# Rows and row sums of the residual made inside the output projection of a one-layer hybrid trunk

## Chip, cores, metric

The kernel runs on one core of one Trainium2 chip. The metric is the device time of one execution in microseconds (us). Before the change the median of three runs is 2054.77 us (2052.63 to 2055.07).

## What is computed

One decoder layer over 1024 tokens of width 1024, all in float32. Cut to what matters here, the reference does:

```python
mixed = concat([rw_out, sb_out, pool_out], axis=-1)      # three token mixers, 1024 columns
x = x + gt_m * (mixed @ w_out[l])                        # output projection, residual: "x1"
h = rms_norm(x) * (1.0 + sc_f) + sh_f                    # rms_norm: x * rsqrt(mean(x*x, -1) + eps)
ffn = moe_ffn(h, w_router[l], b_router[l], ...)          # 64 experts, 6 per token, and a shared one
x = x + gt_f * ffn
return rms_norm(x) * g_final
```

So x1 is needed twice: with its mean square per token for the normalised input `h` of the router and the experts, and as rows (one token per row) in a DRAM buffer on which the experts' results are added.

## The kernel before, in words

Everything stands transposed in SBUF: 128 partitions are channels, 8 blocks `k` of them make the width of 1024, and the 1024 tokens lie along the free dimension. `hT` and `mixT` are two such arrays (128 x 8 x 1024), `xT` a third. The kernel is a row of blocks, each with one instruction list per engine; a block ends when every engine has finished its list, and only then does the next one start. Within a block engines wait on counters, one per engine (`To`, `Vo`, `So`, `Po` for TensorE, VectorE, ScalarE, GpSimd in the block of the output projection; `Tq`, `Vq`, `Sq`, `Pq` in the next, the routing block). `at("name")` is the count that stands for a named step. Each engine works through its list in order, so an instruction that waits holds all behind it.

The block of the output projection (from line 1295):

- TensorE makes 16 groups of products, `o0` to `o15` (L1357): group `n` gives block `j = n // 2` of output channels for half `h = n % 2` of the tokens, out of 8 products with 128 x 128 weights and 512 moving columns, into bank `n % 4`. The first four groups run interleaved over the weights as these arrive (L1361 to L1371); from n = 4 each group is closed by itself, and waits until VectorE has emptied its bank (L1373).
- VectorE adds each group, times the gate `gt_m`, to `xT` (L1439, step `x1_n`).
- ScalarE squares a finished channel block of 1024 tokens into one of two buffers (L1409, `sq_j`), and TensorE sums squares over the channels with a 128 x 128 array of ones as weights, two products of 512 columns per block (L1341, `sum_j`, into banks 5 and 6), which leaves the sum of a token in all 128 partitions. `sum0` to `sum4` are issued between the groups of products (L1377), `sum5` to `sum7` after the last.
- Then ScalarE takes the root (L1412) and VectorE the reciprocal (L1444) of 2 x (128 x 512) values: `rstd`.
- Then the rows: 64 transposes of 128 x 128 on TensorE (L1388), four to a bank, 16 groups `row_{i}{half}`, each copied by ScalarE into `mixT` (L1417) with the reference's order of channels (a step of 8 elements, 32 bytes, between neighbours), and SyncE writes each of the 8 finished blocks of 128 tokens to DRAM (L1322, 512 KB each, buffer `ffn_rows`). These copies reuse `mixT`, which the products read, so they can't start before `o15`.

The routing block begins with VectorE's scaling of `xT` by `rstd` into `hT` (L1714, 8 operations), ScalarE's shift (L1667), and the router's scores on TensorE (L1571), each channel block as soon as it is there. Transposes of `hT` into rows, copied by ScalarE (L1679) and stored by SyncE (L1516) follow, then the shared expert's products (L1599), which TensorE runs while VectorE works out the routing. In this block SyncE first waits for all eight x1 stores (L1512, counter `x1_saved`), then loads `w_sh_down` (L1513), then stores the rows of h one after the other. ScalarE's copy of the gate (L1682) and VectorE's first product for the shared expert (L1773) wait for `x1_saved` too, since `mixT` is used again.

Of the kernel before, what the change touches and what calls it, by code (L numbers as in the profile page):

```python
# [21 lines left out]
ALU = mybir.AluOpType  # L22
# [53 lines left out]
def build(nc, ins, out, known, stop=None, dump=None):  # L76
# [1218 lines left out]
    with ExitStack() as s:  # L1295
        wo, *sq, zrow = carve([DK * D, T, T, D])
# [5 lines left out]
        x1rows = [mixT[:, i, :] for i in range(TT)]  # L1302
# [4 lines left out]
        def _(sp):  # L1307
# [30 lines left out]
        def sums(pe, t, j):  # L1338
            pe.wait_ge(So.sem, So.at(f"sq{j}"))
            for h in range(NH):  # L1340
                last = nc.tensor.matmul(bank[5 + h][:], ones[:], sq[j % 2][:, h * HALF:(h + 1) * HALF],  # L1341
                                        start=(j == 0), stop=(j == DK - 1))
            t(last, f"sum{j}")

        @block.tensor
        def _(pe):
# [35 lines left out]
            pe.wait_ge(Vo.sem, Vo.at(f"x1_{2 * DK - 1}"))  # L1382
            for n in range(2 * TT):
                i, half = divmod(n, 2)
                if n >= 4:
                    pe.wait_ge(So.sem, So.at(f"row{(n - 4) // 2}{half}"))
                for q in range(4):
                    last = nc.tensor.transpose(bank[n % 4][:, q * P:(q + 1) * P],  # L1388
                                               xT[:, 4 * half + q, i * P:(i + 1) * P], ident[:])
                t(last, f"row{i}{half}")  # L1390

        @block.scalar
        def _(act):
# [16 lines left out]
            act.wait_ge(To.sem, To.at(f"sum{DK - 1}"))  # L1410
            for h in range(NH):
                a(nc.scalar.activation(rstd[:, h * HALF:(h + 1) * HALF], bank[5 + h][:], ACT.Sqrt, scale=1.0 / D,  # L1412
                                       bias=eps_rms[:]), f"rms{h}")
            for i in range(TT):
                for half in range(2):
                    act.wait_ge(To.sem, To.at(f"row{i}{half}"))
                    a(nc.scalar.activation(x1rows[i].rearrange("t (p j) -> t j p", j=DK)[:, 4 * half:4 * half + 4, :],  # L1417
                                           bank[(2 * i + half) % 4][:].rearrange("t (j p) -> t j p", j=4), ACT.Copy),
                      f"row{i}{half}")

        @block.vector
        def _(dve):
# [18 lines left out]
            for h in range(NH):  # L1441
                c_ = slice(h * HALF, (h + 1) * HALF)
                dve.wait_ge(So.sem, So.at(f"rms{h}"))
                v(nc.vector.reciprocal(rstd[:, c_], rstd[:, c_]))  # L1444
# [838 lines left out]
```

## Time and profile before

| | |
|---|---|
| median of 3 runs | 2054.77 us |
| profiled execution | 2052.92 us, of which span 2051.2 us |
| TensorE (PE) busy | 1866.9 us, 91% |
| VectorE (DVE), ScalarE (ACT), GpSimd (POOL) busy | 795.6, 849.4, 374.8 us |
| granted TensorE clock, mean | 0.956 |
| block of the output projection | about 880 to 1027 us of the span |
| routing block | 1027 to 1155 us, then the experts |

Busy shares are means over stages that are bound by different engines, so the stage in question has to be read by itself. In a timeline row the columns are: start (us), length (us), engine, source line, operation, output<-input, shapes, count of instructions merged in the row, and in brackets how long the engine idled ahead of it and which instruction ended that. Each float32 product or weight load of the program shows as two records, a transpose as one. PEclk is the granted share of the full clock: 1.00 is 2.4 GHz, 0.50 is 1.2 GHz.

### The profile page before, as it was taken

Reading aid. Unit: us, or ns where it says so; the run is one execution under the profiler, and the core shown is the slowest. Engines: PE = TensorE matmul, PEld = TensorE weight load, DVE = VectorE, ACT = ScalarE, POOL = GpSimd, SP = SyncE. Lnnn points to the kernel's source line nnn. Section 1 sums busy time; section 2 is a strip of 40 time slices with the busy share of each in tenths; the row PEclk is TensorE's granted clock in tenths of the full one; section 3 lists DMA queues with packets and bytes.
Section 4 is the critical chain, followed back from the end, with each engine's and each line's share of the span. In section 5 each row is a group of like instructions: output and inputs, shape, how many; then the busy total and the mean of one; then the engine's idle time right before and its main releaser. Section 6 shows DMA issues by size and latency. Waiting matters only on the chain. (4 is left out here: it accounts for less than half of the span.)

```text
span 2051.2 us, 38759 instructions
## 1 busy us (share of the span) xinstructions
PE 1866.9 (91%) x12344; PEld 926.3 (45%) x12345; DVE 795.6 (39%) x1390; ACT 849.4 (41%) x1117; POOL 374.8 (18%) x556
## 2 busy tenths in 40 slices
PE   6989898989988988999888879999999999999990
PEld 4434343356567656666544433333333333333330
DVE  6852525636545554520177212222222222222224
ACT  3352535314323423410350245555555555555552
POOL 0030303101101111100021312222222222222220
PEclk8999999979999999999999989999999999999995
DMA  9800100200100100060130549999999999999947
GB/s 384 313 21 0 31 0 0 65 0 2 34 2 3 34 1 3 3 242 0 66 119 21 226 149 290 316 334 338 339 333 334 354 366 343 334 327 334 333 113 260
DMA packets 112546, 346.96 MB, mean 169 GB/s; under 512 B 15040, under 2 KB 36928, under 8 KB 109888
## 3 DMA queue, kind: packets, MB, share of 16 engines
q1 hardware_dynamic: 91072, 282.13, 37.1%
q0 software_dynamic: 19584, 60.31, 12.4%
q10 hardware_dynamic: 1792, 3.17, 0.4%
q8 instruction: 65, 1.06, 0.2%
q14 instruction: 33, 0.27, 0.0%
HBM read 298.92 MB, written 57.67 MB: 174 GB/s over the span
## 5 line engine op out<-in xcount | busy, mean ns | idle before, releaser
L2067 PE MATMUL bank<-hT,ex_xT 128*64 128x512 f32 x1056 | 469.1, 597 | 13.6 <-DVE ex_xT L2168 13.6
L2069 PE MATMUL bank<-ex_wgu,ex_xT 128*64 x1056 | 469.1, 597 | 0.0
L2102 ACT ACTIVATE hT<-ex_wgu 128x2048 f32 x134 | 255.2, 1906 | 60.1 <-DVEq L2162 60.1
L2067 PEld LDWEIGHTS bank<-hT,ex_xT 128*64 128x64 f32 x1056 | 139.8, 137 | 285.4 <-issue 277.6
L2082 PE MATMUL bank<-hT,ex_hidT 128*64 128x512 f32 x536 | 246.0, 602 | 2.8 <-ACT hT L2107 2.8
L2085 PE MATMUL bank<-ex_wd,ex_hidT 128*64 x536 | 246.1, 602 | 0.0
L2176 DVE TENSOR_TENSOR ex_sig<-ex_sig,bank 128x256 f32<-128x256 f32 x66 | 27.8, 421 | 477.4 <-ACT ex_sig L2136 477.4
L2136 ACT ACTIVATE ex_sig<-bank 128x256 f32<-128x256 f32 x66 | 25.3, 384 | 314.1 <-PE bank L2069 314.1
L2069 PEld LDWEIGHTS bank<-ex_wgu,ex_xT 128*64 128x64 f32 x1056 | 139.6, 137 | 0.0
L2107 ACT ACTIVATE hT<-ex_wd 128x2048 f32 x66 | 126.0, 1909 | 0.0
L2082 PEld LDWEIGHTS bank<-hT,ex_hidT 128*64 128x64 f32 x536 | 68.3, 137 | 125.8 <-issue 117.8
L1357 PE MATMUL bank<-mixed,ex_wgu 128*128 128x512 f32 x256 | 112.9, 600 | 2.2 <-DMA ex_wgu<-in_w_out 2.2
L2017 POOL DMA_INDIRECT ffn_rows<-mixed,ex_tok_out x34 | 54.3, 1598 | 307.9 <-DVE mixed L2189 298.9
L2017 POOL DMA_INDIRECT ffn_rows<-hT,ex_tok_out x33 | 52.7, 1596 | 271.4 <-DVE hT L2189 252.9
L1357 PEld LDWEIGHTS bank<-mixed,ex_wgu 128*128 128x128 f32 x256 | 80.4, 314 | 34.3 <-DMA ex_wgu<-in_w_out 3.1
L2189 DVE SCALAR_TENSOR_TENSOR mixed<-bank,ex_wt,mixed 128x512 f32<-128x512 f32 x68 | 51.0, 751 | 71.6 <-PE bank L2085 70.6
L652 PE MATMUL bank<-sb_sp,sb_negle 128*128 128x512 f32 (+3 forms) x144 | 68.0, 557 | 9.0 <-DVE sb_sp L586 8.8
L2189 DVE SCALAR_TENSOR_TENSOR hT<-bank,ex_wt,mixed 128x512 f32<-128x512 f32 x66 | 49.5, 751 | 62.6 <-PE bank L2085 60.7
L479 POOL TENSOR_TENSOR sb_run<-sb_sp,ones 128x128 f32<-128x128 f32 x42 | 19.5, 464 | 276.2 <-DVE sb_sp L586 234.0
L2085 PEld LDWEIGHTS bank<-ex_wd,ex_hidT 128*64 128x64 f32 x536 | 68.3, 137 | 0.1
L594 DVE TENSOR_SCALAR sb_zc<-bank 128x512 f32<-128x512 f32 (+3 forms) x72 | 39.6, 553 | 71.5 <-PE bank L642 71.5
L2040 PEld LDWEIGHTS bank<-ident,mixed 128*128 128x128 f32 x400 | 48.5, 194 | 40.6 <-issue 40.6
(505 smaller groups left out, 3185.2 us busy)
## 6 DMA issues: line engine op xcount, KB each, us to landing
ex_wgu<-in_w_exp_gu SPq DMA_DIRECT2D x64, 2048.0 KB, 9.5
ex_wd<-in_w_exp_down_rows SPq DMA_DIRECT2D x64, 1024.0 KB, 9.5
ada_late<-in_w_ada SPq DMA_DIRECT2D x8, 2048.0 KB, 7.7
wada<-in_w_ada SPq DMA_DIRECT2D x8, 1024.0 KB, 10.7
ex_wgu<-ffn_rows SPq DMA_DIRECT2D x16, 512.0 KB, 9.4
h_rows<-ex_wgu SPq DMA_DIRECT2D x9, 512.0 KB, 2.6
mixed<-in_x SPq DMA_DIRECT2D x8, 512.0 KB, 7.5
x_transposed<-hT SPq DMA_DIRECT2D x1, 4096.0 KB, 17.6
```

The source lines that it names most:

```text
L594: v(nc.vector.tensor_scalar(zc[st % 2][:, lo:hi], bank[st % 4][:, lo:hi], 30.0, None, ALU.min), f"zc{st}")
L652: last = nc.tensor.matmul(bank[st % 4][:, lo:hi], negge[:], spl[st % 4][:, lo:hi], start=False, stop=True, skip_group_check=True)
L1357: return nc.tensor.matmul(bank[n % 4][:], wo[:, k, j::DK], mixT[:, k, h * HALF:(h + 1) * HALF], start=(k == KORDER[0]), stop=(k == KORDER[ ...
L2017: pool.indirect_dma_start(accd, bass.IndirectOffsetOnAxis(ap=tok_out[q % 2][:], axis=0), y[q3 % 2][:], None, compute_op=ALU.add).then_inc( ...
L2040: last = nc.tensor.transpose(bank[k // 4][:, (k % 4) * P:(k % 4 + 1) * P], xb[q][:, k::DK], ident[:])
L2067: nc.tensor.matmul(bank[2 + q % 2][HB:P, :], xbT[q % 2][:, k, HB:P], b_gu[:, k * GU:(k + 1) * GU], start=(k == 0), stop=(k == DK - 1))
L2069: last = nc.tensor.matmul(bank[2 + q % 2][0:HB, :], xbT[q % 2][:, k, 0:HB], wgu[:, bass.ds(slot, 1), k, :].rearrange("p b n -> p (b n)"), ...
L2082: nc.tensor.matmul(bank[6 + h][HB:P, :], hidT[:, k, HB:P], b_down[:, k * D + h * HALF:k * D + (h + 1) * HALF], start=(k == 0), stop=(k == ...
L2085: last = nc.tensor.matmul(bank[6 + h][0:HB, :], hidT[:, k, 0:HB], wd[:, bass.ds(slot, 1), k, h * HALF:(h + 1) * HALF] .rearrange("p b n -> ...
L2102: nc.scalar.activation(b_gu[:, h * KH * GU:(h + 1) * KH * GU], wgu[:, bass.ds(slot, 1), h * KH:(h + 1) * KH, :].rearrange("p b k n -> p (b ...
L2107: nc.scalar.activation(b_down, wd[:, bass.ds(slot, 1), :, :].rearrange("p b k n -> p (b k n)"), ACT.Copy)\
L2189: nc.vector.scalar_tensor_tensor(out=y[q1 % 2][:, hc], in0=bank[6 + h][:], scalar=wt[q1][:], in1=gate[:, hc], op0=ALU.mult, op1=ALU.mult)\
```

## The change

The rows of channel block `j` (8 transposes in two groups of four, banks 4 and 7) are issued between the groups of products, `rows(0)` ahead of group 4, `rows(1)` to `rows(5)` ahead of groups 5, 7, 9, 11 and 13, `rows(6)` after group 15 and `rows(7)` at the very end. They are copied into `hT`, which is free in this block, by ScalarE right after the square of their block; the last of them, and the second half of `rstd`, is copied by VectorE. In the routing block and after it `hT` and `mixT` change roles throughout (`hF = mixT` now holds h; a renaming in some 20 lines, left out below). VectorE adds the squares of blocks 0 to 6 into one array (`add_j`, 128 x 1024). TensorE then sums over channels with squares as weights and one column of ones moving, 8 products of one column for that array and 8 for the squares of block 7, so that sums stand as 8 columns of 128 tokens. Root and reciprocal are taken of 128 x 8 values, and 8 products with a broadcast column as weights and the identity moving spread them over all partitions. The eight stores of x1 rows move to the head of SyncE's list in the routing block.

```diff
-        x1rows = [mixT[:, i, :] for i in range(TT)]
+        x1rows = [hT[:, 4 * g:4 * g + 4, :].rearrange("t i (p j) -> t j i p", j=DK) for g in range(2)]
+        rcol = at_ctx(s, "op_rcol", [P, TT])
@@ sync
-            for i in range(TT):
-                sp.wait_ge(So.sem, So.at(f"row{i}1"))
-                sp.dma_start(accd[i * P:(i + 1) * P, :], x1rows[i]).then_inc(x1_saved, 16)
@@
         def sums(pe, t, j):
-            pe.wait_ge(So.sem, So.at(f"sq{j}"))
-            for h in range(NH):
-                last = nc.tensor.matmul(bank[5 + h][:], ones[:], sq[j % 2][:, h * HALF:(h + 1) * HALF],
-                                        start=(j == 0), stop=(j == DK - 1))
+            for i in range(TT):
+                last = nc.tensor.matmul(bank[5][:, i:i + 1], squares[j][:, i * P:(i + 1) * P], ones[:, 0:1],
+                                        start=(j == 0 and i == 0), stop=(j == 1), skip_group_check=True)
             t(last, f"sum{j}")
+        def rows(pe, t, j):
+            pe.wait_ge(Vo.sem, Vo.at(f"x1_{2 * j + 1}"))
+            for g, b in enumerate((4, 7)):
+                if j >= 1:
+                    pe.wait_ge(So.sem, So.at(f"row{j - 1}{g}"))
+                for q in range(4):
+                    i = 4 * g + q
+                    last = nc.tensor.transpose(bank[b][:, q * P:(q + 1) * P], xT[:, j, i * P:(i + 1) * P], ident[:])
+                t(last, f"row{j}{g}")
@@ tensor
             for n in range(4, 2 * DK):
                 pe.wait_ge(Vo.sem, Vo.at(f"x1_{n - 4}"))
+                if n == 4:
+                    rows(pe, t, 0)
+                if n % 2 and n < 2 * DK - 1:
+                    rows(pe, t, n // 2 - 1)
                 for k in KORDER:
                     last = product(n, k)
                 t(last, f"o{n}")
-                if n % 2:
-                    sums(pe, t, n // 2 - 2)
-            sums(pe, t, DK - 2)
-            sums(pe, t, DK - 1)
-            ... (the 64 transposes of L1383 to L1390)
+            rows(pe, t, DK - 2)
+            pe.wait_ge(Vo.sem, Vo.at(f"add{DK - 2}"))
+            sums(pe, t, 0)
+            pe.wait_ge(So.sem, So.at(f"sq{DK - 1}"))
+            sums(pe, t, 1)
+            pe.wait_ge(Vo.sem, Vo.at("rstd"))
+            for g, b in enumerate((6, 0)):
+                for q in range(4):
+                    last = nc.tensor.matmul(bank[b][:, q * P:(q + 1) * P], rcol[:, 4 * g + q:4 * g + q + 1].to_broadcast([P, P]),
+                                            ident[:], start=True, stop=True)
+                t(last, f"rstd{g}")
+            rows(pe, t, DK - 1)
@@ scalar
+            def row_copies(j):
+                for g, b in enumerate((4, 7)):
+                    act.wait_ge(To.sem, To.at(f"row{j}{g}"))
+                    a(A(x1rows[g][:, j], bank[b][:].rearrange("t (i p) -> t i p", p=P), ACT.Copy), f"row{j}{g}")
             for j in range(DK):
                 act.wait_ge(Vo.sem, Vo.at(f"x1_{2 * j + 1}"))
-                if j >= 2:
-                    act.wait_ge(To.sem, To.at(f"sum{j - 2}"))
-                a(nc.scalar.activation(sq[j % 2][:], xT[:, j, :], ACT.Square), f"sq{j}")
+                if j >= 3:
+                    act.wait_ge(Vo.sem, Vo.at(f"add{j - 2}"))
+                a(nc.scalar.activation(sq[j % 2] if j else sqsum, xT[:, j, :], ACT.Square), f"sq{j}")
+                if j < DK - 2:
+                    row_copies(j)
+            act.wait_ge(To.sem, To.at("sum1"))
+            a(A(rcol[:], bank[5][:, 0:TT], ACT.Sqrt, scale=1.0 / D, bias=eps_rms[:]), "rms")
+            row_copies(DK - 2)
+            act.wait_ge(To.sem, To.at("rstd0"))
+            a(A(rstd[:, 0:HALF], bank[6][:], ACT.Copy))
+            act.wait_ge(To.sem, To.at(f"row{DK - 1}0"))
+            a(A(x1rows[0][:, DK - 1], bank[4][:].rearrange("t (i p) -> t i p", p=P), ACT.Copy))
@@ vector
+                if n >= 5 and n % 2:
+                    dve.wait_ge(So.sem, So.at(f"sq{j - 1}"))
+                    v(nc.vector.tensor_tensor(sqsum, sqsum, sq[(j - 1) % 2], ALU.add), f"add{j - 1}")
                 dve.wait_ge(To.sem, To.at(f"o{n}"))
                 ... (x1_n, as before)
+            dve.wait_ge(So.sem, So.at("rms"))
+            v(nc.vector.reciprocal(rcol[:], rcol[:]), "rstd")
+            dve.wait_ge(To.sem, To.at("rstd1"))
+            v(nc.vector.tensor_copy(rstd[:, HALF:T], bank[0][:]))
+            dve.wait_ge(To.sem, To.at(f"row{DK - 1}1"))
+            v(nc.vector.tensor_copy(x1rows[1][:, DK - 1], bank[7][:].rearrange("t (i p) -> t i p", p=P)))
@@ routing block, sync
+            for i in range(TT):
+                sp.dma_start(accd[i * P:(i + 1) * P, :], hT[:, i, :]).then_inc(x1_saved, 16)
             sp.wait_ge(x1_saved, 16 * TT)
```

## Rows read from the trace of the kernel before

**Rows 1.** Timeline of TensorE, end of the output projection and start of routing.

```profile
1004.53 5.31 PE L1341 MATMUL bank<-ex_wgu,ones 128*128 128x512 f32 x12
1009.68 1.91 PE L1388 MATMUL bank<-ident,ex_wd 128*128 128x128 f32 x16
...
1029.51 16.64 PE L1571 MATMUL bank<-hT,wr 128*64 128x512 f32 x32 [6.43 <-ACT hT L1667]
```

**Rows 2.** Timeline of ScalarE over the same stretch and into routing.

```profile
1006.51 1.06 ACT L1409 ACTIVATE ex_wgu<-ex_wd 128x1024 f32<-128x1024 f32 x1 [14.39 <-PE bank L1341]
1009.88 1.27 ACT L1412 ACTIVATE op_rstd<-bank,eps_rms 128x512 f32<-128x512 f32 x2 [2.32 <-PE bank L1341]
1011.04 15.00 ACT L1417 ACTIVATE mixed<-bank 128x512 f32<-128x512 f32 x16
...
1047.92 15.13 ACT L1679 ACTIVATE ex_wgu<-bank 128x512 f32<-128x512 f32 x16
```

**Rows 3.** Timeline of VectorE over the same stretch.

```profile
1004.73 0.75 DVE L1439 SCALAR_TENSOR_TENSOR ex_wd<-bank,mod,ex_wd 128x512 f32<-128x512 f32 x1 [6.12 <-PE bank L1357]
1010.60 6.56 DVE L1444 RECIPROCAL op_rstd<-op_rstd 128x512 f32<-128x512 f32 x2 [5.12 <-ACT op_rstd L1412]
1026.89 10.53 DVE L1714 SCALAR_TENSOR_TENSOR hT<-ex_wd,mod,op_rstd 128x1024 f32<-128x1024 f32 x8 [9.73 <-PEq L1295]
...
1084.86 0.20 DVE L1770 RECIPROCAL rt_wsum<-rt_wsum 128x8 f32<-128x8 f32 x1
```

**Rows 4.** Timeline of TensorE: one in-loop pair of sums, and a later spreading by identity.

```profile
973.63 1.88 PE L1341 MATMUL bank<-ex_wgu,ones 128*128 128x512 f32 x4
...
1060.32 2.08 PE L1591 MATMUL bank<-ident,mod 128*128 128x128 f32 x16 [0.28 <-ACT ex_wgu L1679]
```

**Rows 5.** Weight loads by line and shape: busy us, mean ns of one | idle before.

```profile
L1357 PEld LDWEIGHTS bank<-mixed,ex_wgu 128*128 128x128 f32 x256 | 80.4, 314 | 34.3 <-DMA ex_wgu<-in_w_out 3.1 <-issue 3.0
L215 PEld LDWEIGHTS bank<-ones,ada_late_sum 128*128 128x128 f32 x64 | 15.4, 334 | 0.4 <-issue 0.2
L1591 PEld LDWEIGHTS bank<-ident,mod 128*128 128x128 f32 x16 | 1.9, 189 | 0.5 <-ACT ex_wgu L1679 0.5
```

**Rows 6.** Timeline of TensorE: the one-column products of L215.

```profile
428.96 15.14 PE L215 MATMUL bank<-ones,ada_late_sum 128*128 128x1 f32 x64
```

**Rows 7.** Single lines: instructions, ns minimum/median/maximum, first and last start.

```profile
L2227 ACT ACTIVATE fi_ss<-fi_ss,eps_rms x8: 294/294/295, 2024.7 to 2044.3; 128x1 f32<-128x1 f32 x8
L1690 ACT ACTIVATE op_rstd<-bank x4: 597/597/597, 1069.3 to 1124.5; 128x512 f32<-128x512 f32 x4
L1417 ACT ACTIVATE mixed<-bank x16: 1091/1146/1163, 1011.0 to 1024.9; 128x512 f32<-128x512 f32 x16
L345 DVE COPY hT<-bank x8: 691/691/692, 5.5 to 15.2; 128x512 f32<-128x512 f32 x8
```

**Rows 8.** Stretches: length, PE, PEld, DVE, ACT, POOL busy (count), PEclk, DMA share, GB/s.

```profile
434.00:435.00 1.00, 1.00 (x6) 1.00 (x6) 0.00 (x0) 0.59 (x1) 0.00 (x0) 0.62 0.00 0
1020.00:1023.00 3.00, 2.18 (x15) 1.31 (x13) 0.00 (x0) 3.00 (x4) 0.00 (x0) 1.00 0.69 276
1024.00:1025.00 1.00, 0.00 (x0) 0.00 (x0) 0.00 (x0) 1.00 (x3) 0.00 (x0) 0.88 0.50 201
1034.00:1035.00 1.00, 1.00 (x3) 0.27 (x2) 0.96 (x2) 0.83 (x2) 0.00 (x0) 0.51 0.00 0
1035.00:1036.00 1.00, 1.00 (x3) 0.28 (x2) 1.00 (x1) 0.97 (x1) 0.00 (x0) 1.00 0.00 0
```

**Rows 9.** Timeline of SyncE's queue: its DMA issues.

```profile
1028.68 0.38 SPq L1513 DMA_DIRECT2D mixed<-in_w_sh_down  x1
1050.00 13.39 SPq L1516 DMA_DIRECT2D h_rows<-ex_wgu  x8
```

**Rows 10.** DMA issues: queue, count, KB each, median us from issue to landing.

```profile
x_transposed<-hT SPq DMA_DIRECT2D x1, 4096.0 KB, 17.6
mixed<-in_w_sh_down SPq DMA_DIRECT2D x1, 1024.0 KB, 4.9
```

More of the change, by code:

```diff
@@ L1295, in build @@
     with ExitStack() as s:
-        wo, *sq, zrow = carve([DK * D, T, T, D])
+        wo, *sq, sqsum, zrow = carve([DK * D, T, T, T, D])
+        squares = [sqsum, sq[(DK - 1) % 2]]
         wo = wo.rearrange("p (k n) -> p k n", k=DK)
@@ L1440, in _ @@
                                                  in1=xT[:, j, c_], op0=ALU.mult, op1=ALU.add), f"x1_{n}")
[L1441 to L1444, printed above, removed]
+            dve.wait_ge(So.sem, So.at("rms"))
[4 more added lines that the diff above has]
+            v(nc.vector.tensor_copy(x1rows[1][:, DK - 1], bank[7][:].rearrange("t (i p) -> t i p", p=P)))
         for x in (To, Vo, So, Po, Ty, Vy, Sy, Py):
@@ L1449, in build @@
         return
-    actT, wd = mixT[:, 0:FK, :], mixT[:, FK:2 * FK, :]
+    hF = mixT
+    actT, wd = hT[:, 0:FK, :], hT[:, FK:2 * FK, :]
     with ExitStack() as s:
         gsig = [rstd[:, b * HALF:(b + 1) * HALF] for b in range(2)]
-        gate = mixT[:, 2 * FK, :]
+        gate = hT[:, 2 * FK, :]
         *trows, oh6, sc, sel, g8, tmp, M, Mrun, rank = carve([D] * 4 + [TOPK * TT * NE] + 5 * [TT * NE] + [(TT + 1) * NE, TT * NE])
@@ L1464, in build @@
         half2 = at_ctx(s, "rt_half2", [P, 6])
-        place1 = [mixT[:, 6 + b, :].rearrange("t (i p) -> t i p", p=P) for b in range(2)]
+        place1 = [hT[:, 6 + b, :].rearrange("t (i p) -> t i p", p=P) for b in range(2)]
         block1 = [at_ctx(s, f"rt_block_onehot{b}", [P, TT, 2, NB]) for b in range(2)]
@@ L1570, in _ @@
                 for h in range(NH):
-                    last = nc.tensor.matmul(bank[h][0:NE, :], wr[:, k, :], hT[:, k, h * HALF:(h + 1) * HALF],
+                    last = nc.tensor.matmul(bank[h][0:NE, :], wr[:, k, :], hF[:, k, h * HALF:(h + 1) * HALF],
                                             start=(k == 0), stop=(k == DK - 1))
@@ L1585, in _ @@
                     last = nc.tensor.transpose(bank[4 + n % 4][:, q * P:(q + 1) * P],
-                                               hT[:, 4 * half + q, i * P:(i + 1) * P], ident[:])
+                                               hF[:, 4 * half + q, i * P:(i + 1) * P], ident[:])
                 t(last, f"half{n}")
@@ L1599, in gate_up @@
                     last = nc.tensor.matmul(bank[n % 4][:], (wu if x else wg)[:, k, fk * P:(fk + 1) * P],
-                                            hT[:, k, h * HALF:(h + 1) * HALF], start=(k == 0), stop=(k == DK - 1))
+                                            hF[:, k, h * HALF:(h + 1) * HALF], start=(k == 0), stop=(k == DK - 1))
                 t(last, f"gu{n}")
@@ L1713, in _ @@
             for k in range(DK):
-                v(stt(out=hT[:, k, :], in0=xT[:, k, :], scalar=mod[:, SC_F, k:k + 1], in1=rstd[:],
+                v(stt(out=hF[:, k, :], in0=xT[:, k, :], scalar=mod[:, SC_F, k:k + 1], in1=rstd[:],
                       op0=ALU.mult, op1=ALU.mult), f"scaled{k}")
@@ L1901, in build @@
         wgu, wd = ring_gu, ring_d
-        b_gu = hT[:, 0:4, :].rearrange("p k t -> p (k t)")
-        b_down = hT[:, 4:6, :].rearrange("p k t -> p (k t)")
-        xb = [hT[:, 7, :], mixT[:, 2 * FK + 1, :], mixT[:, 2 * FK + 2, :], mixT[:, 2 * FK + 3, :]]
+        b_gu = hF[:, 0:4, :].rearrange("p k t -> p (k t)")
+        b_down = hF[:, 4:6, :].rearrange("p k t -> p (k t)")
+        xb = [hF[:, 7, :], hT[:, 2 * FK + 1, :], hT[:, 2 * FK + 2, :], hT[:, 2 * FK + 3, :]]
         xbT = [at_ctx(s, f"ex_xT{b}", [P, DK, P]) for b in range(2)]
```

22 lines of the change are left out of this document (2 added, 20 removed).

## The prediction

> **What bounds the kernel now.** I read the timelines of the three engines at the end of the output projection first, then durations of single lines, weight loads, the clock in short stretches, and the DMA issues. The mean busy share (TensorE 91%) says nothing here: the question is what happens between the last product group and the next block. VectorE's last addition x1_15 starts at 1004.73, the moment group o15 is there; the routing block's first VectorE operation starts at 1026.89 [rows 3]. These 22.16 us are one chain. TensorE still has six pairs of sum records, 5.31 us [rows 1]; the root begins at 1009.88 [rows 2]; then ScalarE copies 16 row groups back to back for 15.00 us, to 1026.04 [rows 2]. The transposes only feed it: the first 16 take 1.91 us [rows 1], and from then on a bank must be emptied first. VectorE's reciprocal of 2 x 512 values, 6.56 us [rows 3], ends at 1017.2, well beside the copies; after it VectorE idles 9.73 us. So ScalarE's copies set the end of the block, and nothing of them can be earlier, as the target is `mixT`. Then the block ends 0.85 us after the last copy, and TensorE starts the scores at 1029.51 [rows 1]. Everything behind waits for this, so a microsecond out of the chain is a microsecond of the kernel.
>
> Ahead of o15 the loop is bound by TensorE: each x1_n waits for its products (6.12 us idle) and each square for sums (14.39 us) [rows 2, 3]. There only TensorE's own instructions count.
>
> **The loop.** Removed: five pairs of sums. A further record costs (5.31 - 1.88) / 8 = 0.429 us [rows 1, 4], four make 1.72, five pairs 8.6 us. Added: six groups of 8 transposes at 1.91 / 16 = 0.12 us [rows 1], 0.96 each. After them the first product's weight load, 314 ns [rows 5], is no longer covered by a 512-column product; exposed it costs between nothing and 0.31 us per group, and I take 0.1. That is 6 x 1.06 = 6.4 us (5.8 to 7.6). Net gain 2.2 us (1.0 to 2.8). The rest hides under the 13.7 us of two product groups: ScalarE's square 1.06 and two copies of 1.15 [rows 2, 7] make 3.4; VectorE's two additions of 0.75 [rows 3] and one of 1024 columns, at most twice 0.75, make 3.0. No wait of `rows(j)` bites: the block's x1 is a product group old by then, and at n = 4, where it is not, x1_1 starts 0.75 us after x1_0 while TensorE still closes o2 and o3 (1.7 us). Were the cover gone, each pair of copies would show as 2.3 us.
>
> **The tail**, counted from the start of x1_15 (0; before, the next block starts at 22.16).
> - TensorE: rows(6) from -0.2 to 0.8. The 8 one-column products on the added squares are 16 records, bound by weight loads. Their weights are contiguous as in L1591, whose load is 189 ns [rows 5] and whose 16 records take 2.08 us [rows 4]: 2.1 us, to 2.9. x1_15 ends at 0.75 and the last square at 1.9 [rows 2, 3], so they are covered. The second eight: to 5.0. Bounds: L215's one-column products, with weights in steps of 32 bytes (334 ns), take 15.14 / 64 = 0.237 us a record [rows 5, 6], which would add 32 x 0.107 = 3.4 us; were they free, the square at 1.9 would be the limit, 3.1 us less.
> - ScalarE's root of 8 columns 0.29 [rows 7], VectorE's reciprocal 0.20 [rows 3], with 0.05 between engines: 5.6. The old 6.56 us reciprocal goes, but it was not on the chain.
> - TensorE spreads in two halves, as L1591: 1.04 each, at full clock 6.7 and 7.8. ScalarE meanwhile copies rows 6, which stand ready but are queued behind the root: 5.35 to 7.65; then half of `rstd`, 0.60 [rows 7], to 8.3. Nothing else waits in ScalarE's queue but the last row copy.
> - rows(7): two groups of 0.48, each waiting for its bank (ScalarE's 6.5 and 7.65): 8.2 and 8.7. ScalarE's copy to 9.4. VectorE's strided copy out of PSUM is in no row. Unstrided it is 0.69; ScalarE's goes from 0.60 unstrided to 1.15 strided [rows 7]; so 0.69 to 1.3, and I take 1.0: 9.7.
> - End of block: 0.85 us before, in which SyncE also had an issue of some 0.3 to make; now 0.5: 10.2. At full clock the tail thus gains 12.0 us.
>
> **The clock.** TensorE's granted clock was still 1.00 while the one-column stream of L215 began at 428.96, and fell within 434 to 435 (0.62) [rows 6, 8], 5.4 us on. In the tail such a stream begins at 0.8, which puts the fall at 6.2, inside the spreading. Products that stream 128 columns then take about twice as long: spreading ends at 7.2 and 9.3, the last transposes at 10.3 and 11.2, and the block at 11.2 + 1.0 + 0.5 = 12.7. I take this: gain 9.5 us. The scores begin at half clock anyway, before as after: 16.64 us [rows 1] for 32 records that need 32 x 0.429 + 0.16 = 13.9, with 0.51 in 1034 to 1035 and 1.00 after [rows 8]. If it stays up, 2.5 us here and up to 2.7 us there come on top.
>
> On transposes row and rule differ. In 1020 to 1023, after ten microseconds of transposes alone, the clock was 1.00 [rows 8]; it fell only in 1024 to 1025. The Trainium skill, "TensorE: Matmul & The Clock Gate", Part 4: PE-mode transpose, says that transposes do not count as work for the full clock. By the trace the sum stands; what the rule would do in the loop is a rival below.
>
> The Trainium skill, "SBUF — State Buffer" (its note on cachelines), says that a float32 access is free of penalty up to steps of 16 bytes. By it VectorE's copy with 32-byte steps would be at the upper end, 1.3 us, and the sum 0.3 us worse; the doubling of ScalarE's copy agrees.
>
> **What moves.** The eight x1 stores, 4 MB, now begin with the routing block R. One issue of 4 MB took 17.6 us to land [rows 10]; with eight issues `x1_saved` comes at R + 13 to R + 21, before at R + 1.8 [rows 9]. Behind that wait on SyncE stand the load of `w_sh_down` and all stores of h rows, the first at R + 23.1 [rows 9]. ScalarE's ninth row copy needs the first of these landed: R + 21.0 + 8 x 0.945 = R + 28.6 [rows 2]. `w_sh_down` itself takes 4.9 [rows 10] and is used by GpSimd 20 us later still. Cost nothing, margin some 2 to 8 us; beyond it each microsecond counts.
>
> **Sum.** 9.5 + 2.2 = 11.7 us. The profiled execution took 2052.92, so 2041.2; it lay 1.85 below the median, so against 2054.77 I forecast 2043.1 us.
>
> **Rivals.**
> - Main case, chance 0.73: gain 8 to 17 us, time 2038 to 2047. Its upper end is the clock that stays up and free weight loads.
> - Part of it is eaten, 0.15: one-column products at L215's pace at half clock (3.4 us and more, since nothing covers the second eight), or `x1_saved` beyond R + 22. Gain 4 to 8: 2047 to 2050.5. For it: no row shows contiguous one-column loads of 128 columns; against it, the 189 ns loads.
> - The rows don't leave the tail, 0.03: if ScalarE's copies lagged, all would still stand behind the root, 15.00 us. Against it: 3.4 us of work in 13.7. Time within 4 us of before.
> - Slower, 0.04: each of the six transpose groups in the loop costs the full clock. Returning to it took from 1029.51 to 1035 after the start of the scores [rows 1, 8], 5.5 us at half, 2.75 lost; six times that is 16.5, against 11.7 gained: 2059.6. It decides from five groups of six. This is the rule on transposes carried into the loop. Against it: 0.96 us of transposes between 13.7 of dense products, and the clock held through ten times as many.
> - More than 17 us, 0.05: loads overlapped beyond what L1591 shows and a warm start of the scores.
>
> **How the numbers follow.** A measurement of this kernel tells about 0.2%, 4.1 us, from no change. Faster 0.92, same 0.04, slower 0.04. The range 2036.5 to 2048.5 leaves out half of the eaten case, the far end of the last one, and both cases at or above the old time.
>
> **What would show it.** In the changed profile: the next block starts 12 to 13 us after x1_15 (10 if PEclk stays at 1.00 to the end); from one group o_n to the next but one 14.8 us where rows lie between, 15.45 before; ScalarE idle from 1.9 to 5.0 in the tail; one-column records spaced 0.13; reciprocal 0.2; in routing the same lengths as before up to the first h-row store, which still follows its copy. Wrong it would be if ScalarE's copies of blocks 0 to 5 stood behind the last product group, if PEclk fell within the loop, or if ScalarE or SyncE waited for x1 stores in routing.

## The result, and the profile after

The changed kernel takes 2041.81 us, the median of four runs (2041.11 to 2044.15); the kernel before took 2054.92 beside it (2052.63 to 2058.22). The ratio is 0.9935, with a 95% interval of 0.9920 to 0.9951. The forecast was 2043.1. The profiled execution took 2041.11 us, its span is 2039.4, its mean granted clock 0.955.

Three points cut the span: the start of x1_0, the start of x1_15, and the start R of the routing block (VectorE's first scaling).

| us | x1_0 to x1_15 (loop) | x1_15 to R (tail) | R to the end | span |
|---|---|---|---|---|
| before | 93.46 | 22.16 | 1024.31 | 2051.2 |
| after | 90.87 | 10.88 | 1025.04 | 2039.4 |
| difference | -2.59 | -11.28 | +0.73 | -11.8 |

The three stages add up to -13.14. The other 1.34 us stand ahead of x1_0 (911.27 before, 912.61 after), in work that no edit touches; the same changed kernel gave 914.12 there in another execution.

The loop first. Timeline of TensorE after the change (start, length, engine, line, operation, tiles, count, idle and releaser):

```profile
937.48 1.04 PE L1350 MATMUL bank<-ident,ex_wd 128*128 128x128 f32 x8
938.36 14.02 PE L1365 MATMUL bank<-mixed,ex_wgu 128*128 128x512 f32 x32
952.22 1.04 PE L1350 MATMUL bank<-ident,ex_wd 128*128 128x128 f32 x8
...
1003.28 1.04 PE L1350 MATMUL bank<-ident,ex_wd 128*128 128x128 f32 x8
1004.15 3.63 PE L1339 MATMUL bank<-ones,ex_wgu 128*128 128x1 f32 x32
1008.38 3.50 PE L1397 MATMUL bank<-ident,op_rcol 128*128 128x128 f32 x16 [0.59 <-DVE op_rcol L1460]
1011.67 1.27 PE L1350 MATMUL bank<-ident,ex_wd 128*128 128x128 f32 x8
1016.98 16.59 PE L1594 MATMUL bank<-mixed,wr 128*64 128x512 f32 x32 [4.04 <-ACT mixed L1690]
```

The first three rows are the pattern of the loop: 8 transposes, two groups of products (32 records), 8 transposes, with no idle time and 14.74 us from one to the next. The other rows answer to [rows 1]: where six pairs of sum records and the start of 64 transposes stood, there are 8 transposes, 32 one-column records at 0.11 us each, 16 records of spreading, and the last 8 transposes. The scores are as long as before (16.59 against 16.64).

Timeline of ScalarE over the tail, the rows that answer to [rows 2]:

```profile
1004.26 1.06 ACT L1425 ACTIVATE ex_wgu<-ex_wd 128x1024 f32<-128x1024 f32 x1 [12.68 <-DVE ex_wd L1457]
1007.82 0.27 ACT L1429 ACTIVATE op_rcol<-bank,eps_rms 128x8 f32<-128x8 f32 x1 [2.50 <-PE bank L1339]
1007.98 2.00 ACT L1419 ACTIVATE hT<-bank 128x512 f32<-128x512 f32 x2
1010.21 0.60 ACT L1432 ACTIVATE op_rstd<-bank 128x512 f32<-128x512 f32 x1 [0.22 <-PE bank L1397]
1012.53 1.08 ACT L1434 ACTIVATE hT<-bank 128x512 f32<-128x512 f32 x1 [1.73 <-PE bank L1350]
```

Timeline of VectorE, against [rows 3]:

```profile
1003.48 0.75 DVE L1457 SCALAR_TENSOR_TENSOR ex_wd<-bank,mod,ex_wd 128x512 f32<-128x512 f32 x1 [4.98 <-PE bank L1365]
1008.12 0.20 DVE L1460 RECIPROCAL op_rcol<-op_rcol 128x8 f32<-128x8 f32 x1 [3.89 <-ACT op_rcol L1429]
1011.91 0.69 DVE L1462 COPY op_rstd<-bank 128x512 f32<-128x512 f32 x1 [3.59 <-PE bank L1397]
1012.97 1.07 DVE L1464 COPY hT<-bank 128x512 f32<-128x512 f32 x1 [0.36 <-PE bank L1350]
1014.36 10.53 DVE L1737 SCALAR_TENSOR_TENSOR mixed<-ex_wd,mod,op_rstd 128x1024 f32<-128x1024 f32 x8 [0.32 <-PEq L1295]
```

The block of 15.00 us of copies is gone; ScalarE has 3.1 us of row copies left, with idle time between them. The chain runs over TensorE: one-column sums, root, reciprocal, spreading, transposes, VectorE's strided copy (1.07 us), and 0.32 us to the next block.

The clock, in short stretches (length, busy us and count of PE, PEld, DVE, ACT, POOL, then PEclk, DMA share, GB/s):

```profile
910.00:1003.00 93.00, 93.00 (x252) 68.60 (x252) 18.05 (x21) 19.52 (x19) 0.00 (x0) 1.00 0.04 16
1008.00:1009.00 1.00, 0.62 (x4) 0.63 (x5) 0.20 (x1) 1.00 (x3) 0.00 (x0) 0.86 0.00 0
1011.00:1012.00 1.00, 1.00 (x7) 1.00 (x6) 0.09 (x1) 0.00 (x0) 0.00 (x0) 0.50 0.00 0
1012.00:1013.00 1.00, 0.93 (x8) 0.69 (x6) 0.64 (x2) 0.47 (x1) 0.00 (x0) 0.94 0.00 0
1016.00:1022.00 6.00, 5.03 (x6) 1.44 (x7) 5.86 (x5) 5.31 (x5) 0.12 (x1) 0.50 1.02 404
```

It stays at 1.00 through the whole loop and falls within 1008 to 1009, some 0.3 us after the spreading began. It is still 0.50 in 1011 to 1012, so to the end of the spreading, and comes back only in the midst of the last transposes (0.94 in 1012 to 1013). When the scores begin it is at one half again. SyncE's queue, against [rows 9]:

```profile
1014.31 7.88 SPq L1534 DMA_DIRECT2D ffn_rows<-hT  x8
1026.46 0.38 SPq L1536 DMA_DIRECT2D hT<-in_w_sh_down  x1
1037.42 13.37 SPq L1539 DMA_DIRECT2D h_rows<-ex_wgu  x8
```

The load behind the wait for `x1_saved` is issued at R + 12.1, and the first h-row store at R + 23.06, where it was before (R + 23.1).

### The profile page after: what moved, and what is told of

Its sections match the earlier page's. It is cut to its first block and busy times, and to the rows that moved or that the text cites. A ratio compares the mean times of both kernels' runs of the same rounds, so it can differ in the third digit from the quotient of the medians.

```text
span 2039.4 us, 38804 instructions
## 1 busy us (share of the span) xinstructions
PE 1856.9 (91%) x12360; PEld 925.7 (45%) x12361; DVE 796.5 (39%) x1397; ACT 848.8 (42%) x1116; POOL 374.7 (18%) x556
## 3 DMA queue, kind: packets, MB, share of 16 engines
q8 instruction: 65, 1.06, 0.2%
## 5 line engine op out<-in xcount | busy, mean ns | idle before, releaser
L2090 PE MATMUL bank<-mixed,ex_xT 128*64 128x512 f32 x1056 | 470.2, 598 | 14.6 <-DVE ex_xT L2191 14.6
L2125 ACT ACTIVATE mixed<-ex_wgu 128x2048 f32 x134 | 255.3, 1906 | 59.1 <-DVEq L2185 59.1
L2090 PEld LDWEIGHTS bank<-mixed,ex_xT 128*64 128x64 f32 x1056 | 139.8, 137 | 287.5 <-issue 279.6
L2105 PE MATMUL bank<-mixed,ex_hidT 128*64 128x512 f32 x536 | 244.4, 598 | 2.7 <-ACT mixed L2130 2.7
L2040 POOL DMA_INDIRECT ffn_rows<-mixed,ex_tok_out x67 | 107.0, 1597 | 580.3 <-DVE mixed L2212 549.8
L2212 DVE SCALAR_TENSOR_TENSOR mixed<-bank,ex_wt,hT 128x512 f32<-128x512 f32 x134 | 100.7, 751 | 134.5 <-PE bank L2108 132.5
L2130 ACT ACTIVATE mixed<-ex_wd 128x2048 f32 x66 | 126.0, 1909 | 0.0
L2105 PEld LDWEIGHTS bank<-mixed,ex_hidT 128*64 128x64 f32 x536 | 67.9, 136 | 124.9 <-issue 117.0
L2063 PEld LDWEIGHTS bank<-ident,hT 128*128 128x128 f32 x400 | 48.5, 194 | 40.6 <-issue 40.6
L2051 POOL DMA_INDIRECT hT<-h_rows,ex_tok_in x49 | 51.8, 1057 | 41.7 <-POOL ex_wt L2048 41.7
## 6 DMA issues: line engine op xcount, KB each, us to landing
x_transposed<-hT SPq DMA_DIRECT2D x1, 4096.0 KB, 17.6
```

The lines of the kernel that those rows point to most:

```text
L2040: pool.indirect_dma_start(accd, bass.IndirectOffsetOnAxis(ap=tok_out[q % 2][:], axis=0), y[q3 % 2][:], None, compute_op=ALU.add).then_inc( ...
L2051: pool.indirect_dma_start(xb[q3], None, hpad, bass.IndirectOffsetOnAxis(ap=tok_in[q3][:], axis=0), bounds_check=T - 1, oob_is_err=False).t ...
L2063: last = nc.tensor.transpose(bank[k // 4][:, (k % 4) * P:(k % 4 + 1) * P], xb[q][:, k::DK], ident[:])
L2090: nc.tensor.matmul(bank[2 + q % 2][HB:P, :], xbT[q % 2][:, k, HB:P], b_gu[:, k * GU:(k + 1) * GU], start=(k == 0), stop=(k == DK - 1))
L2105: nc.tensor.matmul(bank[6 + h][HB:P, :], hidT[:, k, HB:P], b_down[:, k * D + h * HALF:k * D + (h + 1) * HALF], start=(k == 0), stop=(k == ...
L2125: nc.scalar.activation(b_gu[:, h * KH * GU:(h + 1) * KH * GU], wgu[:, bass.ds(slot, 1), h * KH:(h + 1) * KH, :].rearrange("p b k n -> p (b ...
```

## The experiments

### The two halves of the change

**Rows only** keeps the rows in the loop and the moved stores, and puts the old sums, root and reciprocal back:

```diff
@@ the changed kernel
-            for i in range(TT):
-                last = nc.tensor.matmul(bank[5][:, i:i + 1], squares[j][:, i * P:(i + 1) * P], ones[:, 0:1], ...)
+            pe.wait_ge(So.sem, So.at(f"sq{j}"))
+            for h in range(NH):
+                last = nc.tensor.matmul(bank[5 + h][:], ones[:], sq[j % 2][:, h * HALF:(h + 1) * HALF], ...)
@@ vector
+            for h in range(NH):
+                dve.wait_ge(So.sem, So.at(f"rms{h}"))
+                v(nc.vector.reciprocal(rstd[:, c_], rstd[:, c_]))
 ... (sums issued between and behind the groups, squares and root as before; no additions, no spreading; ScalarE makes both of the last row copies)
```

> The rows of x1 are made in the loop as in the change, but the squares are summed with the array of ones as before (two 512-column products a block) and the root and reciprocal are taken of 2 x 512 values. Theory (both halves are needed; TensorE's loop pays for the rows what the sums on columns give back): loop 6 x 0.87 = 5.2 us longer than before; tail from the start of x1_15 to the next block: sums 5 to 7 and rows 6 to 5.9, root to 7.6, reciprocal of 6.6 us to 13.7, block at 14.0 instead of 22.2. Net gain about 3 us: 2052, ratio 0.9985, next to nothing. Rival (moving ScalarE's 15 us of row copies off the chain is the gain, the sums are trimming): gain 10 us or more, 2045 or less.

Measured: 2053.34 us, ratio 0.9993 (0.9983 to 1.0002). Loop 99.45, tail 13.63. The timeline of VectorE shows what ends the tail:

```profile
1011.90 0.75 DVE L1450 SCALAR_TENSOR_TENSOR ex_wd<-bank,mod,ex_wd 128x512 f32<-128x512 f32 x1 [6.12 <-PE bank L1365]
1018.64 6.57 DVE L1455 RECIPROCAL op_rstd<-op_rstd 128x512 f32<-128x512 f32 x2 [5.99 <-ACT op_rstd L1425]
1025.53 5.25 DVE L1728 SCALAR_TENSOR_TENSOR mixed<-ex_wd,mod,op_rstd 128x1024 f32<-128x1024 f32 x4 [0.32 <-PEq L1295]
```

ScalarE's last copy ends at 1021.07, so the reciprocal of 2 x 512 values, which lay beside the copies before, is now the end of the chain. The loop pays 99.45 - 93.46 = 5.99 us for six groups of transposes (5.2 expected), the tail gives back 8.53: 2.54 net in the trace. For the whole kernel this gain is within the noise, as the interval of the ratio holds 1.

**Columns only** is the kernel before, with the squares added up, sums, root and reciprocal on columns, and the spreading; the 64 transposes and ScalarE's 16 copies stay behind the loop:

```diff
@@ the kernel before
-                if n % 2:
-                    sums(pe, t, n // 2 - 2)
-            sums(pe, t, DK - 2)
-            sums(pe, t, DK - 1)
+            pe.wait_ge(Vo.sem, Vo.at(f"add{DK - 2}"))
+            sums(pe, t, 0)
+            pe.wait_ge(So.sem, So.at(f"sq{DK - 1}"))
+            sums(pe, t, 1)
@@ before the fifth of the 16 groups of transposes
+                    ... (8 products with rcol as weights: the spreading)
```

> Sums on columns with additions on VectorE and root and reciprocal of 128 x 8 values as in the change; the rows stay where they were, after the last product, all copied by ScalarE into mixT and stored there. Theory: loop 8.6 us shorter than before; tail 21.3 to 22 us, since the root comes 1.3 us earlier but the copies stall 1 us while TensorE spreads rstd at half clock. Gain 9 us: 2046, ratio 0.9955. Rival (the rows make the gain): at most 3 us, 2052.

Measured: 2045.97 us, ratio 0.9961 (0.9950 to 0.9972). Loop 84.88, so the removed pairs were worth 8.58; tail 23.34, longer than before. Timeline of ScalarE:

```profile
1002.01 0.27 ACT L1420 ACTIVATE op_rcol<-bank,eps_rms 128x8 f32<-128x8 f32 x1 [2.53 <-PE bank L1342]
1002.96 3.87 ACT L1424 ACTIVATE mixed<-bank 128x512 f32<-128x512 f32 x4 [0.69 <-PE bank L1397]
1008.83 11.29 ACT L1424 ACTIVATE mixed<-bank 128x512 f32<-128x512 f32 x12 [2.00 <-PE bank L1397]
```

The 16 copies still follow one another behind the loop, now cut by 2.00 us in which TensorE spreads. That gap, and the first 16 transposes at half clock (3.65 us), put the tail above the 21.3 to 22 expected. The two halves gain 2.54 and 7.40, together 9.94 in loop and tail; the change gains 13.87. The other 3.9 us come only with both together: the columns take away the reciprocal that limits rows only, the rows take away the copies that limit columns only.

### Must the rows lie in the loop?

**Late, shared** is columns only with the row copies divided: the first half of each block of tokens by ScalarE, the second by VectorE.

```diff
@@ columns only
-                for half in range(2):
+                for half in range(1):
                     ... (ScalarE's copy)
@@ vector
+            for i in range(TT):
+                ... (at i == 2 the two copies of rstd)
+                dve.wait_ge(To.sem, To.at(f"row{i}1"))
+                v(nc.vector.tensor_copy(x1rows[i].rearrange("t (p j) -> t j p", j=DK)[:, 4:8, :], bank[(2 * i + 1) % 4]...), f"row{i}1")
```

> As cols_only, but VectorE copies every second row group. All 64 transposes stay after the last product. Theory (TensorE's work is the same wherever the transposes stand, and the loop position only hides ScalarE's copies, which two engines can also keep up with): loop 8.6 us shorter than before, i.e. 6 us shorter than in the change; tail 16.5 us, against 10.9 in the change; time that of the change within 1 us, about 2042. Rival (the rows must be inside the loop): 2046 or more, since half of 16 copies at 1.07 and the transposes would be exposed.

Measured: 2042.21 us, ratio 0.9940 (0.9926 to 0.9953). Loop 84.87, tail 17.11: together 101.98, against 101.75 for the change. Timeline of TensorE:

```profile
1000.14 2.77 PE L1399 MATMUL bank<-ident,ex_wd 128*128 128x128 f32 x16
1002.71 2.80 PE L1391 MATMUL bank<-ident,op_rcol 128*128 128x128 f32 x16
1005.35 5.71 PE L1399 MATMUL bank<-ident,ex_wd 128*128 128x128 f32 x48
```

The last 48 transposes take 5.71 us, 0.48 for four, and the copies of one engine come 0.95 us apart, so that two engines keep pace with TensorE. In the loop the same 48 transposes cost 5.99. So what left the chain is ScalarE's copying, not the transposes: taking it out by the loop or by a second engine gives the same time. (The tail is 0.6 us over the 16.5 expected: the transposes and the spreading ahead of these rows ran at a fallen clock, 2.77 and 2.80 us.)

### The order within the tail

**Last rows first** issues the transposes of block 7 ahead of the spreading, into banks 1 and 2, so that they fill the wait for root and reciprocal. ScalarE and VectorE then copy these rows ahead of `rstd`:

```diff
             sums(pe, t, 1)
+            rows(pe, t, DK - 1)
             pe.wait_ge(Vo.sem, Vo.at("rstd"))
             ... (the spreading)
-            rows(pe, t, DK - 1)
```

> The changed kernel with the rows of the last channel block transposed ahead of the spreading of rstd, into banks 1 and 2, in the time in which TensorE waits for root and reciprocal. Theory: tail 10.1 us instead of 10.9, gain 0.8 us on the change, seen in the timeline only. Rival: the transposes push the spreading back by as much as they take, 0.4 us later, and nothing is gained since the copy of rstd then ends the block.

Measured: 2041.39 us, ratio 0.9932 (0.9918 to 0.9946); tail 9.71, 1.17 shorter than the change's. Timeline of TensorE:

```profile
1008.44 1.95 PE L1350 MATMUL bank<-ident,ex_wd 128*128 128x128 f32 x8
1010.18 2.70 PE L1398 MATMUL bank<-ident,op_rcol 128*128 128x128 f32 x16
```

The stretch just ahead of the transposes:

```profile
1008.20:1008.40 0.20, 0.20 (x3) 0.20 (x4) 0.00 (x0) 0.00 (x0) 0.00 (x0) 0.81 0.00 0
```

The clock falls ahead of the transposes here (they take 1.95 us, where at full clock they take 1.04) and is back within the spreading, so the tail is even shorter than the 10.1 expected. Part of that is luck: in this execution the clock fell 3.4 us after the one-column stream began, in the changed kernel 4.6. In the medians the two kernels cannot be told apart.

**Spread by transposes** replaces, on top of that, the products of the spreading by transposes of the broadcast column:

```diff
-                    last = nc.tensor.matmul(bank[b][:, q * P:(q + 1) * P], rcol[:, 4 * g + q:4 * g + q + 1].to_broadcast([P, P]),
-                                            ident[:], start=True, stop=True)
+                    last = nc.tensor.transpose(bank[b][:, q * P:(q + 1) * P],
+                                               rcol[:, 4 * g + q:4 * g + q + 1].to_broadcast([P, P]), ident[:])
```

> The changed kernel with two edits in the tail: the last rows are transposed ahead of the spreading (into banks 1 and 2), and the root's columns are spread by 8 transposes of a broadcast column (one record each) in place of 8 products (two records each). Theory: the spreading, 2.7 us in the run with the first edit alone, halves to 1.0 to 1.5 us; tail from x1_15 to the next block 8.5 us against 9.7 with the first edit alone and 10.9 in the change. Time 2 us below the change, at the edge of what five rounds tell. Rival: VectorE's and ScalarE's copies of rstd and rows are as late as TensorE, tail stays at 9.7.

Measured: 2040.62 us, ratio 0.9917 (0.9900 to 0.9934); tail 8.17. The changed kernel itself ran beside it as the mark:

> The changed kernel once more, for a tighter ratio to the kernel before and beside the variant with the spreading by transposes. 2041 to 2043 us, ratio 0.9935; the same loop (90.9 us from the first x1 to x1_15) and tail (10.9 us), while what comes after the tail (1025.0 us in its profile, 1024.3 before) varies by a microsecond from execution to execution.

It gave 2041.41 us, ratio 0.9927 (0.9911 to 0.9943), loop 90.87 and tail 10.88 as in its first profile. Timeline of TensorE with transposes:

```profile
1010.49 1.07 PE L1350 MATMUL bank<-ident,ex_wd 128*128 128x128 f32 x8
1011.40 1.81 PE L1398 MATMUL bank<-ident,op_rcol 128*128 128x128 f32 x8
```

Eight records do what sixteen did, and here they ran at half clock. TensorE no longer ends the tail: ScalarE's last copy of `rstd` ends at 1014.20, and the next block starts at 1014.50. The tail is 2.71 us shorter than the change's in the trace; the two medians differ by 0.8 us, and their intervals overlap, so for the whole kernel the gain of this edit is not shown.

### The clock in the tail

**Filler** puts two of the block's own products (four records), into a bank that nobody reads any more, between the two halves of the one-column sums (the output does not depend on them):

```diff
             sums(pe, t, 0)
+            for k in range(2):
+                nc.tensor.matmul(bank[1][:], wo[:, k, 0::DK], mixT[:, k, 0:HALF], start=True, stop=True)
```

> The changed kernel with two more 512-column products (4 records, 1.7 us, result unused) between the two groups of one-column products in the tail. In the change the granted clock fell 4.4 us after the one-column products began, just as the spreading started, and the spreading took 3.50 us. Theory (the stream of one-column products is what lets the clock fall): clock 1.00 through the spreading, which takes 2.0 us; tail 10.9 + 1.7 - 1.5 = 11.1 us. Rival (the fall comes at its time after the last product group whatever stands between): spreading at half clock throughout, tail 12.6 us or more.

Measured: 2043.62 us (one run); tail 11.09. Stretches and timeline of TensorE:

```profile
1003.00:1017.00 14.00, 11.42 (x74) 9.77 (x72) 3.28 (x5) 4.74 (x6) 0.52 (x2) 1.00 0.00 0
```

```profile
1006.02 1.84 PE L1339 MATMUL bank<-ones,ex_wgu 128*128 128x1 f32 x16
1007.73 2.08 PE L1393 MATMUL bank<-mixed,ex_wgu 128*128 128x512 f32 x4
1009.65 1.84 PE L1339 MATMUL bank<-ones,ex_wgu 128*128 128x1 f32 x16
1012.09 2.05 PE L1399 MATMUL bank<-ident,op_rcol 128*128 128x128 f32 x16 [0.59 <-DVE op_rcol L1462]
```

The clock is 1.00 throughout, and the spreading takes 2.05 us instead of 3.50. From the start of the spreading to R it is 1016.44 - 1012.09 = 4.35 us here and 1014.36 - 1008.38 = 5.98 in the changed kernel: the clock costs the tail 1.63 us. The filler costs 1.8 itself, so nothing is gained by it. It shows the cause: without wide products in it, the one-column stream, though TensorE shows as fully busy, lets the clock fall.

How soon varies from execution to execution. Nine of the profiles have the stream unbroken (the changed kernel, twice; columns only; late, shared; last rows first; spread by transposes; warm; and the two kernels with more stores below). Read in stretches of 0.2 us, the clock falls between 3.4 us (columns only, last rows first, warm) and 4.9 us (late, shared) after the first one-column product, in the profile of the changed kernel above 4.6. Columns only and late, shared have no transposes ahead of the stream, so these are not needed for the fall. With the filler there is no fall before 1017, eleven microseconds after the stream's start. Tails of single profiles are therefore to be compared with some care: the fall alone moves them by several tenths of a microsecond.

**Warm** starts from spread by transposes and puts products in time in which TensorE only waits: one after the spreading, three at the head of the routing block, each 256 columns wide, into a bank that is not read (the output does not depend on them).

```diff
                 t(last, f"rstd{g}")
+            nc.tensor.matmul(bank[3][:, 0:256], ident[:], xT[:, 0, 0:256], start=True, stop=True)
@@ routing block, tensor
+            for q in range(3):
+                nc.tensor.matmul(bank[3][:, 0:256], ident[:], xT[:, q, 0:256], start=True, stop=True)
             pe.wait_ge(w_in["r"], 16)
```

> The variant with the last rows first and the spreading by transposes, and besides four products of 256 columns whose result is unused: one after the spreading, three at the head of TensorE's list in the routing block, in the 3.9 us in which TensorE would idle until the first scores. Theory (the scores run at half clock for their first 5 us because TensorE idles ahead of them): clock back at 1.00 at or soon after the scores' start, their 32 records in 14 to 15 us in place of 16.2, everything behind 1.5 to 2 us earlier, about 2039. Rival: four short products are too little work, or themselves at half clock push the scores back, and the scores take 16 us as before.

Measured: 2037.76 us (2034.55 to 2040.10), ratio 0.9903 (0.9887 to 0.9920), the lowest median of all. Stretches, then the timeline of TensorE:

```profile
1012.00:1013.00 1.00, 1.00 (x7) 1.00 (x6) 0.43 (x1) 1.00 (x3) 0.00 (x0) 0.50 0.00 0
1018.00:1030.00 12.00, 12.00 (x29) 3.84 (x28) 8.35 (x11) 9.07 (x8) 0.00 (x0) 1.00 0.83 318
```

```profile
1013.89 0.60 PE L1401 MATMUL bank<-ex_wd,ident 128*128 128x256 f32 x2
1015.10 1.53 PE L1592 MATMUL bank<-ex_wd,ident 128*128 128x256 f32 x6 [0.61 <-PEq L1295]
1017.72 13.92 PE L1597 MATMUL bank<-mixed,wr 128*64 128x512 f32 x32 [1.08 <-ACT mixed L1693]
```

The clock came back at about 1013.7, ahead of the added products, and did not fall again before the scores, as it did in the changed kernel. The scores, at full clock from their first record, take 13.92 us: the 13.9 that the prediction had worked out for them. From R to the first expert product it is 163.47 us, 2.47 less than the 165.94 of spread by transposes, as expected of a warm start; the tail was 8.81 and not 8.17, since in this execution the clock fell before the last transposes (1.95 us). In all eleven other profiles the scores begin at half clock and take 15.4 to 16.7 us. The interval of the ratio overlaps those of spread by transposes and of the change run again, so the trace of one execution shows that the scores gained, and it is not shown that the kernel as a whole is faster than these two.

### The stores of x1

How far may `x1_saved` move? **Stores twice** writes the x1 rows a second time, **stores thrice** a second and a third time, into buffers that nothing reads, and every wait for `x1_saved` includes them:

```diff
             for i in range(TT):
                 sp.dma_start(accd[i * P:(i + 1) * P, :], hT[:, i, :]).then_inc(x1_saved, 16)
+            for i in range(TT):
+                sp.dma_start(again[i * P:(i + 1) * P, :], hT[:, i, :]).then_inc(x1_saved, 16)
-            sp.wait_ge(x1_saved, 16 * TT)
+            sp.wait_ge(x1_saved, 32 * TT)
```

> The changed kernel, but the eight x1 stores are issued three times (12 MB, two of the copies into scratch DRAM buffers), and everything that waits for the x1 stores waits for all of them. In the changed kernel they are done 12.1 us after the routing block's start R, and the first h-row store is issued at R + 23.1. Theory (the stores are hidden, with a margin of some 10 us, behind it every microsecond counts): done at R + 33 to 34, the first h-row store 10 us later than its copy, ScalarE's ninth row copy late by 8 to 11 us, routing block longer by that, total 2050 us. Rival (the h-row stores and the waits for x1 have slack far beyond that): within 2 us of the change.

> The changed kernel with the eight x1 stores issued twice (8 MB) and all waits for both sets. With three sets the stores were done at R + 33.8 and ScalarE stalled 13.2 us for the first h-row store, which puts the point from which a late store costs at R + 20.6. Theory (each microsecond behind that point costs one): done at R + 22.5 to 23.5, stall 2 to 3 us, total about 2044. Rival (the stall is a matter of queues filled with 12 MB, not of the order on SyncE): no stall.

Measured: thrice 2057.71 us (one run), with R to the end 1040.7 against 1025.0; twice 2042.65 (one run), 1027.3. Timelines of SyncE's queue and of ScalarE, stores thrice:

```profile
1049.13 0.38 SPq L1540 DMA_DIRECT2D hT<-in_w_sh_down  x1
```

```profile
1056.98 7.68 ACT L1706 ACTIVATE ex_wgu<-bank 128x512 f32<-128x512 f32 x8 [13.19 <-DMA h_rows<-ex_wgu]
```

and stores twice:

```profile
1036.18 0.38 SPq L1539 DMA_DIRECT2D hT<-in_w_sh_down  x1
```

```profile
1043.01 7.64 ACT L1705 ACTIVATE ex_wgu<-bank 128x512 f32<-128x512 f32 x8 [0.77 <-PE bank L1611]
```

With `x1_saved` at R + 33.8 (R is 1015.30) ScalarE's ninth row copy waits 13.19 us for the landing of the first h rows, as the prediction's paragraph on what moves describes it. Expected were 8 to 11; the h-row stores also landed later (7.3 us median, 2.9 in the changed kernel).

With `x1_saved` at R + 22.5 (R is 1013.63) the first h-row store is still issued at R + 23.06, as in the changed kernel, and the ninth copy waits 0.77 us, where the expectation had 2 to 3. The row names TensorE, but TensorE had itself been waiting for ScalarE's banks; by its other wait the copy needs the first h rows landed, and these stores take 4.3 us now (median). So the margin ends at about R + 22.5. The change, at R + 12.1, has some ten microseconds left.

A late store costs more than its wait. From R to the first expert product stores twice takes 168.43 us, 2.50 more than the changed kernel's 165.93. Behind the short wait the granted clock fell, as these stretches show, first of stores twice (from R + 28.4), then of the changed kernel (from R + 27.6):

```profile
1042.00:1050.00 8.00, 6.03 (x35) 4.77 (x35) 7.42 (x40) 7.23 (x9) 0.00 (x0) 0.79 0.82 335
1042.00:1050.00 8.00, 6.23 (x41) 4.62 (x42) 7.45 (x49) 8.00 (x10) 0.00 (x0) 1.00 0.71 290
```

By wait and clock together the shared expert's products start 1.39 us late (R + 36.66 against R + 35.27), and most of the other microsecond comes from a later stretch at half clock, from R + 69 to 80 where the changed kernel is back at full clock at R + 76.5. In thrice, 13.19 us of wait became 15.7 from R to the end. Thrice lost clearly, against all runs of the changed kernel (2038.68 to 2044.41); the loss of twice shows in the trace only, its time lies within them.

## Why the prediction was right, and where not

The time (2043.1 against 2041.8), the direction and the mechanism held: the copies left the chain, and the chain that is left runs as the sum has it. Sizes were off. Loop and tail together gained 13.87 us where 11.7 were summed, and the stretch behind R gave 0.73 back, which stood in no term, so the time came out closer than the terms did. By steps:

- **What bounds the stage.** Right: ScalarE's copies were the end of the chain. That the reciprocal "was not on the chain" is right for the kernel before, and rows only shows what it left unsaid: it was next in line. Alone the rows bring 2.54 us, on top of the columns 13.87 - 7.40 = 6.47.
- **The loop.** Removed 8.58 (columns only) against 8.6 forecast; added 5.99 against 6.4, 1.00 per group and not 1.06. From the first transpose to the first product it is 0.88 us (937.48 to 938.36), so a transpose costs 0.11 rather than 0.12, and some 0.12 a group is left, which fits the first product's exposed weight load, put at 0.1; no run shows that load by itself. From group to group it is 14.74 us, 14.8 forecast. Net 2.59 against 2.2.
- **The one-column records.** 0.11 us each (3.63 for 32), 0.13 forecast: they end 4.30 us after x1_15 and not 5.0. Contiguous weights of 128 columns do load faster than those of [rows 6].
- **The clock.** This term was mis-sized most. The clock fell, and inside the spreading, but some 4.6 us after the one-column stream had begun, not 5.4. The 5.4 was one reading of another stream, and in nine profiles of this one it is 3.4 to 4.9 us, so that the fall came inside the spreading and not ahead of it was in part luck. It came back in the midst of the last transposes, which took 1.27 us and not twice their length. The price is 1.63 us (filler) against 2.5. The spreading took 3.50 us where 3.7 stood in the sum, and from its end to that of the transposes it was 1.06 us and not 1.9.
- **Copy and end of block.** 1.07 against 1.0, and 0.32 against 0.5. With the terms above: 12.7 - 0.7 (sums) - 0.2 (spreading) - 0.84 (last transposes) + 0.1 (copy) - 0.18 (block end) is the 10.88 measured.
- **The reach of the rules.** The rival "slower", in which each transpose group in the loop costs the full clock, fell: PEclk is 1.00 from 910 to 1003 and no product is longer. The Trainium skill, "TensorE: Matmul & The Clock Gate", Part 4: PE-mode transpose, says that transposes do not count toward the full clock; by this trace 0.9 us of them between 13.7 us of products leave the clock at 1.00. The strided copy of VectorE takes 1.07 us against 0.69 unstrided [rows 7]. The Trainium skill, "SBUF — State Buffer", its note on cachelines, has steps beyond 16 bytes pay a penalty; the trace agrees in direction, and the loss is about half, short of the 1.3 us of the upper bound.
- **What moves.** `x1_saved` came at R + 12.1, just ahead of the 13 to 21 given; the one issue of [rows 10] that the range was taken from took 17.6 us for as many bytes. It cost nothing. The edge at R + 22 was about right (stores twice), but behind it a microsecond of wait costs more than a microsecond, as the clock falls too.
- **Behind R.** "The same lengths as before" held for the scores and up to the first h-row store. It did not hold to the experts: from R to the first expert product it is 165.93 us, before 164.86. VectorE's waits of both kernels (us in total, times, longest), before:

```profile
DVE ex_xT L2168 <- DMA ffn_rows<-mixed: 30.7, 1, 30.7
```

and after:

```profile
DVE ex_xT L2191 <- DMA ffn_rows<-mixed: 31.9, 1, 31.9
```

The wait behind the stores of the shared expert is 1.2 us longer. All five kernels with rows in the loop and column sums that run the old start of routing show 165.9 to 166.1; rows only, with the same change of buffers and the same stores, shows 164.85, late, shared 164.93, columns only 164.45. (The buffers and stores of the last two are those of before.) So neither the buffers and the position of the stores nor the column sums explain it by themselves. What does stays open.

Of the rivals, the main case came, at 13.1 us by the medians.

## What to carry to other kernels

When a chain's limit is one engine's copying, ask what ran beside it: here each half of the change alone left a limit that the other half removed, and a second engine for the copies was worth as much as moving them into the loop. Order the remaining chain so that work which needs no result fills the waits, and try a transpose in place of a float32 product that only spreads a column (here the tail became shorter in the trace, the whole kernel not measurably). Before a stage of wide products that starts after an idle stretch, look at the granted clock: products in time that is idle anyway made the stretch from R to the experts 2.5 us shorter in the one profile taken.

## What the runs showed of the hardware

- A stream of one-column products shows TensorE as fully busy, and yet the granted clock fell to 0.50, in nine profiles 3.4 to 4.9 us after the stream's start; with four records 512 columns wide between its halves it stayed at 1.00 (one profile).
- A wait of 4.04 us ahead of the scores meant a start at half clock; with eight records of 256 columns in and ahead of it the clock was 1.00, and the 32 records took 13.92 us instead of 15.4 to 16.7 (one profile against eleven).
- A transpose of a broadcast column spreads it with one record where the float32 product has two.
- Copies out of PSUM with a step of 32 bytes: VectorE 1.07 us, ScalarE 1.08 to 1.15, where unstrided they take 0.69 and 0.60.
